# The last embedding product of a layer, made behind the last gate product

**Profiler page.** The page is one execution under the profiler, slowest core; times in us unless marked ns, Lnnn a source line. Parts: engine busy times, 40 slices in busy tenths (PEclk is TensorE's granted clock), DMA queues, the critical chain, the costliest instruction groups (busy, mean ns, idle before and its releaser), DMA issues.

```text
span 1359.3 us, 16179 instructions
## 1 busy us (share of the span) xinstructions
PE 1352.9 (100%) x6417; PEld 1137.5 (84%) x6417; DVE 693.2 (51%) x1063; ACT 561.1 (41%) x870; POOL 605.7 (45%) x455
## 2 busy tenths in 40 slices
PE   9999999999999999999999999999999999999998
PEld 8888888888888888888888888888888888888887
DVE  7996445145553223274769955451445432343743
ACT  6365454255542222224444554443555322222242
POOL 3544252444344454454554542434333444544543
PEclk9999999999999999999999999999999999999999
DMA  7322222222222332333333222223222223323322
GB/s 207 94 86 94 63 82 74 93 80 91 78 78 93 102 99 94 108 101 98 96 101 94 85 94 62 78 70 101 78 78 81 90 94 107 95 93 110 105 97 93
DMA packets 68268, 126.32 MB, mean 93 GB/s; under 512 B 9040, under 2 KB 37984, under 8 KB 68192
## 3 DMA queue, kind: packets, MB, share of 16 engines
q1 hardware_dynamic: 66960, 124.72, 29.5%
q10 hardware_dynamic: 1232, 0.55, 0.1%
HBM read 123.15 MB, written 2.10 MB: 92 GB/s over the span
## 4 chain that ended last, share of the span: by engine, by line
PE 98%; DMA 1%; ACT 1%; DVE 0%; POOL 0%; SPq 0%; issue 0%
PE ps L491 31%; PE ps L493 31%; PE ps L492 31%; PE ps L773 1%; PE ps L708 1%; PE ps L809 1%; PE ps L695 1%; PE ps L541 0%; DMA x<-x_in 0%; PE ps L556 0%; PE ps L551 0%; DMA par<-par_in 0%; ACT w_hi L981 0%; PE ps L627 0%; SPq L397 0%; POOL w_lo L466 0%
## 5 line engine op out<-in xcount | busy, mean ns | idle before, releaser
L464 POOL TENSOR_TENSOR w_lo<-w_raw,w_hi 128x512 fp32r<-128x512 f32 x222 | 304.2, 1370 | 729.4 <-ACT w_hi L981 729.2
L491 PE MATMUL ps<-h_hi,w_hi 128*128 128x512 f32 (+1 forms) x1160 | 452.6, 390 | 0.0
L493 PE MATMUL ps<-h_hi,w_lo 128*128 128x512 f32 (+1 forms) x1160 | 450.2, 388 | 0.0
L492 PE MATMUL ps<-h_lo,w_hi 128*128 128x512 f32 (+1 forms) x1160 | 450.0, 388 | 0.0
L981 ACT ACTIVATE w_hi<-w_raw 128x1024 fp32r<-128x1024 f32 x227 | 238.6, 1054 | 174.3 <-PE ps L493 169.6
L466 POOL TENSOR_TENSOR w_lo<-w_raw,w_hi 128x512 fp32r<-128x512 f32 x222 | 304.2, 1370 | 0.0
L491 PEld LDWEIGHTS ps<-h_hi,w_hi 128*128 128x128 f32 x1160 | 217.9, 188 | 45.2 <-DVE h_lo L1342 1.0
L493 PEld LDWEIGHTS ps<-h_hi,w_lo 128*128 128x128 f32 x1160 | 217.8, 188 | 45.0
L492 PEld LDWEIGHTS ps<-h_lo,w_hi 128*128 128x128 f32 x1160 | 217.9, 188 | 43.4
L1778 DVE SCALAR_TENSOR_TENSOR m_part<-th,ps 128x512 f32<-128x512 f32 x48 | 33.0, 687 | 237.9 <-PE ps L493 237.7
L1207 ACT ACTIVATE th<-ps 128x512 f32<-128x512 f32 x48 | 28.7, 597 | 183.5 <-PE ps L493 183.5
(11 more groups left out here) (330 smaller groups left out, 1989.0 us busy)
## 6 DMA issues: line engine op xcount, KB each, us to landing
w_raw<-w_in SPq DMA_DIRECT2D x180, 512.0 KB, 3.5
w_raw<-w_in SPq DMA_DIRECT2D x92, 128.0 KB, 2.5
w_raw<-w_in SPq DMA_DIRECT2D x36, 256.0 KB, 3.0
x<-x_in SPq DMA_DIRECT2D x8, 256.0 KB, 5.1
w_raw<-w_in SPq DMA_DIRECT2D x32, 64.0 KB, 2.1
out_x<-x SPq DMA_DIRECT2D x7, 256.0 KB, 3.9
p_raw<-p_in SPq DMA_DIRECT2D x2, 512.0 KB, 4.5
w_raw<-w_in ACTq DMA_DIRECT2D x4, 128.0 KB, 2.8
```

What stands on the lines that cost most here:

```text
L464: pool.tensor_tensor(w_lo_t[s][:, 0:4, :], w_raw_t[s][:, 0:4, :], w_hi_t[s][:, 0:4, :].bitcast(F32), ALU.subtract)
L491: pe.matmul(o, a_hi, b_hi, start=first, stop=False, skip_group_check=skip)
L492: pe.matmul(o, a_hi, b_lo, start=False, stop=False, skip_group_check=skip)
L493: return pe.matmul(o, a_lo, b_hi, start=False, stop=last, skip_group_check=skip)
```

**Timings so far.**

- device time, median of 3 runs: 1361.28 us (1361.24 to 1361.36)
- span of the profiled execution: 1359.3 us
- its granted TensorE clock, mean: 1.000
- TensorE matmul busy: 1352.9 us, 100%
- GpSimd busy: 605.7 us, 45%
- ScalarE busy: 561.1 us, 41%
- VectorE busy: 693.2 us, 51%
- TensorE's share of the chain that ended last: 98%

**Task.**

```python
for i in range(DEPTH):                       # DEPTH = 2
    h = rms_norm(x, norm_g[i])
    proj = h @ w_in[i]                       # the mixer's branches start from here
    ...
    x = x + merged @ w_o[i]
    e = p[i] @ w_ple[i]                      # (512, 256) @ (256, 1024)
    x = x + jax.nn.sigmoid(rms_norm(x, ple_norm_g[i]) @ w_ple_gate[i]) * e
```

**Modification.** The eighth embedding product of a layer leaves the run of embedding products. Its two weight blocks are loaded again as a chunk of their own, named `last`, that stands behind the eight gate chunks in the order. TensorE makes this product behind the last gate product, in one piece in the first layer and in two halves of 256 tokens, in two PSUM banks, in the second. VectorE reads it from PSUM instead of from `e`. In the second layer the last gate product is made in one piece instead of two halves, and VectorE scales it in two halves. The first two gate products wait for the copies of embedding products 6 and 5 (before: 6 and 7).

```diff
@@ the order of chunks
-    names += [...] + ["ple0", "ple1"] + [f"gate{d}" for d in range(KD)]
+    names += [...] + ["ple0", "ple1"] + [f"gate{d}" for d in range(KD)] + ["last"]
...
+LAST_PARTS = [[slice(0, SEQ)]] * (DEPTH - 1) + [[slice(0, SEQ // 2), slice(SEQ // 2, SEQ)]]
@@ the chunk's load and its low half
+            if kind == "last":
+                return [(to[:, 0:2, :], w[S_PLE + 1, :, 6:8, :])]
...
+                    if name == "last":
+                        pool.tensor_tensor(w_lo_t[s][:, 0:n, :], w_raw_t[s][:, 0:n, :], w_hi_t[s][:, 0:n, :].bitcast(F32),
+                                           ALU.subtract).then_inc(w_lo_made, 1)
+                        continue
@@ TensorE, tail
-                for d in range(KD):
+                for d in range(KD - 1):
                     if d % 4 == 0:
                         w_hi, w_lo = chunk(l, f"ple{d // 4}")
                     if d >= 2:
-                        pe.wait_ge(e_taken, after(n0 + d - 2))
+                        pe.wait_ge(e_taken, after(e0 + d - 2))
...
                 for d in range(KD):
                     if d < 2:
-                        pe.wait_ge(e_taken, after(n0 + 6 + d))
+                        pe.wait_ge(e_taken, after(e0 + KD - 2 - d))
                     elif d == 2:
                         pe.wait_ge(o_root, after(l))
                     elif d >= 4:
-                        pe.wait_ge(gate_scaled, after(n0 + d - 4))
-                    if l + 1 == DEPTH and d == KD - 1:
-                        w_hi, w_lo = chunk(l, f"gate{d}")
-                        for u, b in enumerate((7, 3)):
-                            for k in range(KD):
-                                c = slice(k * SEQ + u * SEQ // 2, k * SEQ + (u + 1) * SEQ // 2)
-                                last = mm3(bank(b, SEQ // 2), w_hi[:, k, :], w_lo[:, k, :], h_hi[:, c], h_lo[:, c],
-                                           k == 0, k == KD - 1)
-                            last.then_inc(done(l, f"gate{d}") if u else last_half, 1)
-                        continue
+                        pe.wait_ge(gate_scaled, after(g0 + d - 4))
                     project(l, f"gate{d}", 4 + d % 4)
+
+                w_hi, w_lo = chunk(l, "last")
+                for u, c in enumerate(LAST_PARTS[l]):
+                    pe.wait_ge(gate_scaled, after(g0 + 4 + u))
+                    n = c.stop - c.start
+                    mm3(bank(4 + u, n), w_hi[:, 0, :], w_lo[:, 0, :], p_hi[:, 0, c], p_lo[:, 0, c], True, False)
+                    last = mm3(bank(4 + u, n), w_hi[:, 1, :], w_lo[:, 1, :], p_hi[:, 1, c], p_lo[:, 1, c], False, True)
+                    last.then_inc(done(l, "last") if c.stop == SEQ else last_half, 1)
@@ ScalarE, tail
-                for d in range(KD):
+                for d in range(KD - 1):
...
                     act.activation(e[:, d, :], bank(4 + d % 2), ACT.Copy).then_inc(e_taken, 1)
...
                     if d and l + 1 < DEPTH:
+                        if d == KD:
+                            weights_up_to(l, "last", 3)
                         act.wait_ge(x_made, after(n0 + d - 1))
                         gained(l + 1, d - 1)
@@ VectorE, tail
                 def weighed(d):
                     t = o_t[:, d % 2, :]
                     dve.wait_ge(gate_tanh, after(n0 + d))
-                    dve.wait_ge(e_taken, after(n0 + KD - 1))
-                    settle(dve.scalar_tensor_tensor(t, t, 1.0, e[:, d, :], ALU.add, ALU.mult))
+                    if d < KD - 1:
+                        dve.wait_ge(e_taken, after(l * (KD - 1) + KD - 2))
+                        settle(dve.scalar_tensor_tensor(t, t, 1.0, e[:, d, :], ALU.add, ALU.mult))
+                    else:
+                        dve.wait_ge(*end_of(l, "last"))
+                        settle(dve.scalar_tensor_tensor(t, t, 1.0, bank(4), ALU.add, ALU.mult))
                     dve.scalar_tensor_tensor(tile(x, d), t, 0.5, tile(x, d), ALU.mult, ALU.add).then_inc(x_made, 1)
 
                 def last_tile(d):
-                    for u, b in enumerate((7, 3)):
-                        c = slice(u * SEQ // 2, (u + 1) * SEQ // 2)
-                        t, to, from_e = o_t[:, d % 2, c], tile(x, d)[:, c], e[:, d, c]
+                    dve.wait_ge(*end_of(l, f"gate{d}"))
+                    dve.wait_ge(x_made, after(n0 + d - 2))
+                    for c in LAST_PARTS[l]:
+                        dve.tensor_tensor(o_t[:, d % 2, c], bank(7)[:, c], o_r[:, c], ALU.mult).then_inc(gate_scaled, 1)
+                    for u, c in enumerate(LAST_PARTS[l]):
+                        t, to = o_t[:, d % 2, c], tile(x, d)[:, c]
+                        dve.wait_ge(gate_tanh, after(n0 + d + u))
                         if u:
-                            dve.wait_ge(*end_of(l, f"gate{d}"))
+                            dve.wait_ge(*end_of(l, "last"))
                         else:
                             dve.wait_ge(last_half, after(0))
-                            dve.wait_ge(x_made, after(n0 + d - 2))
-                        dve.tensor_tensor(t, bank(b, SEQ // 2), o_r[:, c], ALU.mult).then_inc(gate_scaled, 1)
-                        dve.wait_ge(gate_tanh, after(n0 + d + u))
-                        settle(dve.scalar_tensor_tensor(t, t, 1.0, from_e, ALU.add, ALU.mult))
+                        settle(dve.scalar_tensor_tensor(t, t, 1.0, bank(4 + u, SEQ // 2), ALU.add, ALU.mult))
                         dve.scalar_tensor_tensor(to, t, 0.5, to, ALU.mult, ALU.add).then_inc(x_made, 1)
```

More of the change, by code:

```diff
@@ L63, in chunk_order @@
         names += ([f"gc{d}", f"gc{e}"] if i else []) + [f"yc{i}", f"ga{d}", f"gd{d}", f"yad{d}", f"ga{e}", f"gd{e}", f"yad{e}"]
-    names += [f"wo{d}" for d in range(KD)] + ["ple0", "ple1"] + [f"gate{d}" for d in range(KD)]
+    names += [f"wo{d}" for d in range(KD)] + ["ple0", "ple1"] + [f"gate{d}" for d in range(KD)] + ["last"]
     return names
@@ L378, in width @@
         def width(name):
-            return G if name == "mix" else 8
+            return {"mix": G, "last": 2}.get(name, 8)
         loaded_at, so_far = {}, [0] * RING
@@ L906, in tail @@
             def tail(l):
-                n0 = l * KD
+                n0, e0, g0 = l * KD, l * (KD - 1), l * KD
                 pe.wait_ge(m_done, after(n0 + 6))
@@ L937, in tail @@
                                p_lo[:, 1, :], False, True)
-                    last.then_inc(done(l, f"ple{d // 4}") if d % 4 == 3 else e_ready, 1)
+                    last.then_inc(done(l, f"ple{d // 4}") if d in (3, KD - 2) else e_ready, 1)
                 pe.wait_ge(o_split, after(l))
@@ L1296, in tail @@
                     weights_up_to(l, f"wo{d}", 3)
-                for d in range(KD):
-                    if d % 4 == 3:
+                for d in range(KD - 1):
+                    if d in (3, KD - 2):
                         act.wait_ge(*end_of(l, f"ple{d // 4}"))
                     else:
-                        act.wait_ge(e_ready, after(l * (KD - 2) + d - d // 4))
+                        act.wait_ge(e_ready, after(l * (KD - 3) + d - d // 4))
                     act.activation(e[:, d, :], bank(4 + d % 2), ACT.Copy).then_inc(e_taken, 1)
-                    if d % 4 == 3:
+                    if d in (3, KD - 2):
                         weights_up_to(l, f"ple{d // 4}", 3)
```

**After the run.** The kernel needs nearly the same time, 0.24% more.

The changed kernel takes 1363.99 us (median of 10 runs, 1363.54 to 1364.82) against 1361.11 us before (median of 10 runs, 1360.43 to 1361.45). The ratio is 1.0024, with a 95% interval of 1.0016 to 1.0032: it is slower by about 2.9 us. The profiled execution of the changed kernel took 1363.77 us, and its span is 1362.0 us.

What follows compares the result with a forecast made beforehand. TensorE was taken to bound the kernel, busy for 1352.9 of 1359.3 us. Terms: +2.75 us at the layer boundary, -0.8 + 0.4 at the end, about +2.3 us, giving 1363.6 us, range 1361.4 to 1365.0.

Steps and rivals of the forecast that it cites:

- The late chunks: Layer boundary: second layer's first chunk ready near 682.5, wanted at 680.9 to 681.3; second late by about 1.6 us.
- The first gate's wait for the last copy out of its bank: First gate of each layer waits for an embedding product's last copy: 0.35 to 0.4 us lost per layer.
- the boundary's term: Between the layers: third chunk starts near 693.9 instead of 691.15, 2.75 us lost.
- The end: Behind the last gate: six moved matmuls run during scaling and tanh, hiding part of the tail, 0.8 us gained.
- The sum: Whole kernel: +2.75 at the boundary, -0.8 + 0.4 at the end, about +2.3 us, or 1363.6 us.
- long forms of VectorE's and GpSimd's steps throughout: Rival: long steps throughout, boundary costs 3.8 us, time 1364.6 us; slower by over 0.2% had chance 0.36.
- The other way: Rival: VectorE's chain runs ahead, only the end's gain stays, 1360.6 us; no chance of its own given.

**Why the prediction was right in its mechanism and a little low in its sum.**

The change takes the last of eight embedding products (six matmuls, 1.36 us of TensorE time) out of its place before the gate products and makes it behind the last gate, from a weight chunk of its own. The kernel became slower by about 2.9 us, from 1361.11 to 1363.99 us, a ratio of 1.0024 (1.0016 to 1.0032).

The main cause is the place that the added chunk takes in the order of preparation, and only at the boundary between the two layers. Before TensorE can use a weight chunk, ScalarE makes its high half, three chunks ahead and one chunk for each gate, and GpSimd then its low half. With one more chunk in the order, the second layer's first two chunks were split one gate later, and TensorE stood still in front of them for 1.51 and 1.41 us, where the kernel before waited once, for 0.39 us, at the third chunk. With the preparation run four chunks ahead in the first layer's last gates and all the rest of the change kept, the kernel took 1360.50 us beside 1360.59 us of the kernel before on the same chip, and both gaps were gone. With no part of the change but the later preparation, the kernel before took 1364.82 us. With the change in the first layer alone it took 1364.13 us, in the second alone 1360.29 us. So the loss depends on when the chunks are prepared; the added load, split and product don't make it. A smaller cost, 0.45 us at the first gate of each layer, comes on top by the trace, and a gain of 0.76 us at the end against it.

Point by point:

- **The late chunks.** The prediction said that the first chunk's low half would be ready near 682.5 and TensorE would want it at 680.9 to 681.3; it was ready at 682.65 and wanted at 681.03 (680.80 and one step). It said that the second would be late by 1.6 us; by starts, 687.77 to 689.33, it was 1.56 us. This step held.
- **The first gate's wait for the last copy out of its bank.** The prediction said 0.35 to 0.4 us in each layer; 0.45 us was measured in each. Its sum adds the wait once, for the second layer. The first layer's lies ahead of the starts from which the boundary's term was reckoned, and so inside that term.
- **The end.** The prediction said that the moved product would be hidden behind scaling and tanh and that 0.8 us would be gained. From the second layer's first gate matmul to the last write the changed kernel took 45.99 us against 45.39 us, with 1.36 us of product more inside: 0.76 us gained.
- **The sum.** The mis-sized term is the boundary: 2.75 us forecast, 3.33 us measured. The forecast let the second layer's third chunk start near 693.9 instead of 691.15; it started at 694.30. About 0.2 us of that miss is in the forecast's own addition: its terms (680.33 less 2, plus 1.05 and 3.3) give 682.7 and not "near 682.5" for the first chunk, and 682.70 is when TensorE started. The rest lies in the first two chunks: TensorE took 5.07 and 4.97 us from the start of each to the place at which it wanted the next (682.70 to 687.77, 689.33 to 694.30), where the first chunk of the kernel before took 4.86 us (680.88 to 685.74). By the third chunk's start alone the loss is 3.15 us; the profiled execution of the changed kernel was 0.39 us ahead of the other when the gates began, a lead that it had from its first 25 us, ahead of anything that was changed (24.02 against 24.37 at the first sum of squares), and 0.21 us came back behind the third chunk's start. With the gate's wait in the second layer and the end it is 3.33 + 0.45 - 0.76 = 3.0 us, against a measured 2.9 us and a forecast of 2.3 us. The forecast of 1363.6 us lay 0.4 us below the measurement, inside the range that was given; but it had a change within 0.2% as the likeliest, and the measured 0.24% lies just over that line, with the interval on both sides of it.
- **The other outcomes that it weighed.** It named long forms of VectorE's and GpSimd's steps throughout, the same step taking more than twice as long, as a way to 1364.6 us. They are there, for instance 1.78 us for a VectorE step that takes 0.74 us when GpSimd is idle, but not throughout: of VectorE's ten steps from 674.43 to the last tanh, which releases the second chunk's preparation, three were lengthened in the changed kernel (1.11, 1.05 and 1.63 us instead of about 0.69 us). The other way, VectorE ahead of time and only the end's gain left (1360.6 us), did not come: both chunks were late.

On the long forms: the Trainium skill, page "SBUF — State Buffer", section "SBUF: two separate sides", says that VectorE with two operands from SBUF and GpSimd share one pair of ports, which one of them holds for a whole instruction while the other blocks. The trace agrees in kind: the step that makes the low half of an input tile has 0.74 us beside an idle GpSimd and 1.78 us beside a busy one, and GpSimd's own step 1.29 and 1.74 us, while VectorE's scaling of a gate, which reads one operand from PSUM, keeps 0.69 us for all fifteen gate tiles that the changed kernel scales whole.

**What to carry to other kernels.**

Where weights are prepared a fixed number of chunks ahead, an added chunk, however small, pushes everything behind it one step later. Look for the place at which the next stage's first chunks had the least slack, here about 1 us (679.78 against 680.88 in the kernel before), and widen the look-ahead there together with the addition. And when work moves out of a stretch of a busy engine, ask what the work had covered: here the eighth product had hidden the copy of the seventh, and without it the first gate waited 0.45 us.

**What the runs showed of the hardware.**

One thing was not expected. In the kernel before with the later preparation, TensorE stood still for 2.50 us, and in the 3.36 us from 683.84 on, half a microsecond after it had started again, the granted clock was 0.50 (1.2 GHz of 2.4): matmuls of 448 columns stepped by 0.37 us instead of 0.20 us, and nine of them took 1.5 us longer. In the changed kernel TensorE stood still for 1.51 and 1.41 us and was busy for 5.2 us in between, and the granted clock stayed at 1.00 throughout, as the table of windows shows for the stretch between the gaps and the one behind them:

```profile
682.70:687.80 5.10, 5.10 (x24) 4.43 (x24) 4.50 (x6) 4.57 (x7) 1.78 (x2) 1.00 0.49 134
...
689.30:694.00 4.70, 4.67 (x23) 4.34 (x24) 3.93 (x3) 0.00 (x0) 4.70 (x3) 1.00 0.37 101
```

So one gap of 2.50 us had a slow stretch behind it, and two gaps of 2.9 us together had none. By the rows the slow stretch hardly cost the kernel anything here: the next chunk's low half was not ready before 689.92, and TensorE, through with the first chunk at the usual step by about 688.3 (an estimate from the rows), would have waited for it. Where nothing late follows, the 1.5 us would come on top; no run here shows that. The rows rest on one profiled execution of each kernel. The mean granted clock of the timed executions agrees: it was 0.998 or 0.999 in five of six of the kernel with the gap of 2.50 us and 1.000 in nine of ten of the changed kernel, and 3.36 us at half the clock lower the mean of 1363 us by 0.0012. Whether a gap of that length always lowers the clock was not tried.
